# RWKV-7 chunk algebra as 32x32 blocks, 64-column states and a new VectorE order

## The edit

- Every product within a chunk (scores, powers, inverse, and what is made from them) is issued chunk by chunk, as a 32x32 tile at the chunk's own partitions (q), rather than as a 128x128 matrix over a group. A group's result is then 32 columns wide, and one ScalarE or VectorE instruction covers all three groups.
- rbx and rkx, the keys spread over the chunks with zeros between, are gone; the chunk's rows are chosen by its partitions.
- The head states, updates and steps hold 64 columns (both heads on 128 partitions) where they held 128; the initial states are turned once for all pairs.
- The old inverse update and the squaring of the turned power share a matmul of 64 columns and one VectorE addition.
- VectorE's order: the norm of the pair before (in halves of the reciprocal), rw_keep and the bonus stand between the levels of a pair; the reciprocal of the key norm (in thirds) and pro_kk stand between the state steps; the updates of the three groups are read out together once all are made.
- ScalarE and VectorE each copy a part of the turned inputs. The loop over the first two pairs is written out.

```diff
...
+        rtok = sb("rtok", [P, 3, 3, P], L)
+        rsb = sb("rsb", [P, 2, 2, 3, 4 * C], L)
+        rpl = sb("rpl", [P, 2, 2, 3, C], L)
+        rtq = sb("rtq", [P, 2, 2, 3, 3, C], L)
+        rgh = sb("rgh", [P, 2, 3, P], L)
         rmt = sb("rmt", [P, NCH, P], L)
-        rnw = sb("rnw", [P, NCH, P], L)
+        rnw = sb("rnw", [P, NCH, 64], L)
         rz = sb("rz", [P, T], L)
         ryi = sb("ryi", [P, T], L)
-        rst = sb("rst", [P, 11, P], L)
-        rsi = sb("rsi", [P, P], L)
+        rst = sb("rst", [P, 11, 64], L)
...
                 t["rw_feats"].next(pe)
+                if ahead:
+                    t["rw_evac"].next(pe, 2)
                 for g, (g0, n) in enumerate(GROUPS):
                     for j, src in enumerate((rar[:, 0], rbk[:, 0], rbk[:, 1], rsh[:, 2])):
                         ins = nc.tensor.transpose(ps[0:n, 5 + g, j * P:(j + 1) * P], src[:, g0:g0 + n], K("ident"))
                 for h in range(2):
                     r = slice(64 * h, 64 * h + 64)
                     for g, (g0, n) in enumerate(GROUPS):
-                        ins = nc.tensor.matmul(ps[0:n, h, g0:g0 + n], rar[r, 0, g0:g0 + n], rbk[r, 0, g0:g0 + n], start=True, stop=True)
+                        for c, q in chunk_parts(n):
+                            tc = slice(g0 + C * c, g0 + C * c + C)
+                            ins = nc.tensor.matmul(ps[q, h, C * g:C * g + C], rar[r, 0, tc], rbk[r, 0, tc], start=True, stop=True)
                 t["rw_plain"].made(ins)
+                if not first:
+                    t["rw_out"].next(pe)
+                for h in range(2):
+                    r = slice(64 * h, 64 * h + 64)
+                    for j in range(2):
+                        for g, (g0, n) in enumerate(GROUPS):
+                            for c, q in chunk_parts(n):
+                                tc = slice(g0 + C * c, g0 + C * c + C)
+                                c0 = P * g + 64 * j
+                                ins = nc.tensor.matmul(ps[q, 2 + h, c0:c0 + 64].rearrange("p (a t) -> p a t", a=2), rbk[r, j, tc], rar[r, :, tc], start=True, stop=True)
+                    t["rw_scores"].made(ins)
             def pair(more, ahead):
...
+                def state(c):
+                    return rst[:, 9, :] if c == 8 else rnw[:, 0, :] if c == 1 else rst[:, c, :]
+                def square(level, h):
+                    for g, (g0, n) in enumerate(GROUPS):
+                        for c, q in chunk_parts(n):
+                            plain = rpl[q, level % 2, h, g, :]
+                            if level == 0:
+                                ins = nc.tensor.matmul(ps[q, 6 + h, 64 * g:64 * g + C], plain, rsb[q, 0, h, g, 0:C], start=True, stop=True)
+                            elif level < 3:
+                                ins = nc.tensor.matmul(ps[q, 6 + h, 64 * g:64 * g + 64], plain, rtq[q, level % 2, h, g, 1:3, :], start=True, stop=True)
+                            else:
+                                ins = nc.tensor.matmul(ps[q, 6 + h, 64 * g + C:64 * g + 64], plain, rtq[q, level % 2, h, g, 2, :], start=True, stop=True)
+                    t["rw_grow"].made(ins)
+                    if level == 4:
+                        return
+                    for g, (g0, n) in enumerate(GROUPS):
+                        for c, q in chunk_parts(n):
+                            turned = rtq[q, level % 2, h, g, 1, :] if level else rsb[q, 0, h, g, 0:C]
+                            ins = nc.tensor.matmul(ps[q, 2 + h, C * g:C * g + C], turned, rpl[q, level % 2, h, g, :], start=True, stop=True)
+                    t["rw_squared"].made(ins)
+                t["rw_tok"].next(pe, 2)
+                t["rw_tok_mid"].next(pe)
+                for h in range(2):
+                    t["rw_scored"].next(pe)
+                    square(0, h)
+                for h in range(2):
+                    for g, (g0, n) in enumerate(GROUPS):
+                        for c, q in chunk_parts(n):
+                            c0 = P * g + 64 * h
+                            ins = nc.tensor.matmul(ps[q, 0, c0:c0 + 64], rsb[q, 1, h, g, 0:C], rtok[q, g, 2, 64 * h:64 * h + 64], start=True, stop=True)
+                t["rw_akv"].made(ins)
+                for level in range(1, 5):
                     for h in range(2):
...
+                        t["rw_power"].next(pe)
+                        t["rw_grown"].next(pe)
+                        if level == 1 and h == 0:
+                            t["rw_q"].next(pe)
+                        square(level, h)
+                t["rw_x"].next(pe)
+                for h in range(2):
+                    t["rw_grown"].next(pe)
                     for g, (g0, n) in enumerate(GROUPS):
...
+                        for c, q in chunk_parts(n):
+                            ins = nc.tensor.matmul(ps[q, h, P * g:P * g + P], rtq[q, 1, h, g, 2, :],
+                                                   rtok[q, g, 0:2, 64 * h:64 * h + 64], start=True, stop=True)
+                    t["rw_gh"].made(ins)
+                for h in range(2):
+                    r = slice(64 * h, 64 * h + 64)
+                    t["rw_ghs_odd" if h else "rw_ghs"].next(pe)
+                    for g, (g0, n) in enumerate(GROUPS):
+                        for c, q in chunk_parts(n):
+                            nc.tensor.matmul(ps[r, 2 + c, 160 * g:160 * g + 96], rgh[q, h, g, 0:64], rsb[q, 0, h, g, C:4 * C], start=True, stop=True)
+                        for c, q in chunk_parts(n):
+                            nc.tensor.matmul(ps[r, 2 + c, 160 * g + 96:160 * g + 160], rsb[q, 0, h, g, C:3 * C], rgh[q, h, g, 64:128],
+                                             start=True, stop=False, skip_group_check=True)
+                        for c, q in chunk_parts(n):
+                            ins = nc.tensor.matmul(ps[r, 2 + c, 160 * g + 96:160 * g + 160], rsb[q, 1, h, g, C:3 * C], rtok[q, g, 2, 64 * h:64 * h + 64],
+                                                   start=False, stop=True, skip_group_check=True)
+                t["rw_mn"].made(ins)
+                for h in range(2):
+                    r = slice(64 * h, 64 * h + 64)
+                    for g, (g0, n) in enumerate(GROUPS):
+                        for c, q in chunk_parts(n):
+                            nc.tensor.matmul(ps[r, (0, 1, 6, 7)[c], C * g:C * g + C], rgh[q, h, g, 64:128], rsb[q, 0, h, g, 3 * C:4 * C],
+                                             start=True, stop=False, skip_group_check=True)
+                        for c, q in chunk_parts(n):
+                            ins = nc.tensor.matmul(ps[r, (0, 1, 6, 7)[c], C * g:C * g + C], rtok[q, g, 2, 64 * h:64 * h + 64], rsb[q, 1, h, g, 3 * C:4 * C],
+                                                   start=False, stop=True, skip_group_check=True)
+                t["rw_yi"].made(ins)
+                t["rw_yis"].next(pe)
...
                     rw_keys()
...
                         if k == 7:
                             t["unit_used"].made(ins)
                 t["rw_state"].next(pe)
-                t["rw_zs"].next(pe)
                 for c in range(NCH):
-                    ins = nc.tensor.matmul(ps[:, 4, c * C:(c + 1) * C], rst[:, c if c < 8 else 9, :], rz[:, c * C:(c + 1) * C], start=True, stop=True)
+                    for h in range(2):
+                        r = slice(64 * h, 64 * h + 64)
+                        tc = slice(C * c, C * c + C)
+                        ins = nc.tensor.matmul(ps[r, 4, tc], state(c)[r], rz[r, tc], start=True, stop=True)
                 t["rw_ys"].made(ins)
+                t["rw_bonus"].made(nc.tensor.matmul(ps[:, 0, 0:T], K("heads"), rbonus[:, :], start=True, stop=True))
+                for s2, slot in enumerate((8, 10)):
+                    ins = nc.tensor.transpose(ps[0:64, 2, P * s2:P * s2 + P], rst[:, slot, :], K("ident"))
+                t["rw_final"].made(ins)
                 if ahead:
                     s1 = take()
                     rw_piece(s1, 1, range(0, 5))
...
                 t["rw_y"].next(pe)
...
             def rw_front(first):
-                t["rw_state_turned"].next(act)
-                t["rw_state_put"].made(A(rst[:, 9, :], ps[:, 3, 0:P], ACT.Copy))
+                for g in (0, 2):
+                    n = GROUPS[g][1]
+                    t["rw_turned"].next(act, 1 if g == 0 else 2)
+                    src = ps[0:n, 5 + g, :].rearrange("p (s k) -> p s k", s=4)
+                    A(rsb[0:n, :, :, g, C:3 * C], src[:, 1:3, :].rearrange("p j (h k) -> p j h k", h=2), ACT.Copy)
+                    t["rw_tok"].made(A(rtok[0:n, g, 0:3:2, :], src[:, 0:4:3, :], ACT.Copy))
                 if not first:
                     rw_norm_root()
...
             def pair(p, more, ahead):
-                for level in range(1, 5):
-                    for g, (g0, n) in enumerate(GROUPS):
+                def power(level):
+                    for h in range(2):
                         t["rw_squared"].next(act)
...
```

(172 more changed lines are left out.)

260 lines of the change are left out of this document (61 added, 199 removed).

## The computation

```python
def rwkv7_scan(r, logw, k, v, kk, a, s0):
    def step(s, inp):
        rt, wt, kt, vt, kkt, at = inp
        sa = jnp.einsum('bhij,bhj->bhi', s, -kkt)
        s = (s * jnp.exp(wt)[:, :, None, :] + sa[..., None] * (kkt * at)[:, :, None, :]
             + vt[..., None] * kt[:, :, None, :])
        y = jnp.einsum('bhij,bhj->bhi', s, rt)
        return s, y
...
def ab_mixer(h, s_gla, s_rwkv, s_shift, w, i):
...
    ubs = (ub + w['rwkv_mu'][i] * (ub_prev - ub)).astype(f32)
...
    kk = heads(kb * w['rwkv_k_k'][i].astype(f32))
    kk = kk / jnp.maximum(jnp.sqrt(jnp.sum(kk * kk, axis=-1, keepdims=True)), 1e-12)
    kb = kb * (1.0 + (a - 1.0) * w['rwkv_k_a'][i].astype(f32))
    rh, kh, vh = heads(rb), heads(kb), heads(vb)
    yb, s_rwkv_new = rwkv7_scan(rh, heads(logw), kh, vh, kk, heads(a), s_rwkv.astype(f32))
    bonus = jnp.sum(rh * kh * w['rwkv_r_k'][i].astype(f32), axis=-1, keepdims=True) * vh
    yb = head_groupnorm(yb, w['rwkv_gn_g'][i], w['rwkv_gn_b'][i], RWKV_GN_EPS) + bonus.reshape(B, T, B_WIDTH)
    yb = yb * g
```

## Baseline

| | |
|---|---|
| time, median of 3 (us) | 1846.27 (1844.46 to 1846.88) |
| the profiled execution: own time, span (us) | 1862.97, 1861.3 |
| mean granted TensorE clock | 0.942 |
| busy in the span: PE, PEld, DVE, ACT | 93%, 71%, 20%, 14% |
| chain that ended last: PE, DVE, DMA, ACT, issue | 87%, 5%, 4%, 3%, 2% |

### Its profile

One profiled execution on the slowest core, in us unless ns is written; L12 is line 12 of the kernel. 1 busy time (PEld: TensorE's weight loads), 2 busy tenths in 40 slices (PEclk: granted clock), 3 DMA queues, 4 the chain that ended last, 5 costly groups with the idle time before them and its releaser, 6 DMA issues.

```text
span 1861.3 us, 41459 instructions
## 1 busy us (share of the span) xinstructions
PE 1729.5 (93%) x18521; PEld 1319.9 (71%) x18521; DVE 369.2 (20%) x890; ACT 258.9 (14%) x532; POOL 90.8 (5%) x113
## 2 busy tenths in 40 slices
PE   5788899887889999999999899999999999999997
PEld 3466677665667777777777677767777777677774
DVE  2323656542100000302212112100000010000002
ACT  2412221110000000211211002101011010011012
POOL 0000000006200000000000001000000000000070
PEclk9888999788899999989999896899999999999999
DMA  4121112006964334423333216699999999999995
GB/s 140 35 79 52 40 35 68 1 1 222 358 215 135 124 113 146 147 102 113 124 124 113 68 55 274 262 408 411 424 421 418 423 418 424 416 424 417 424 406 210
DMA packets 167249, 408.93 MB, mean 220 GB/s; under 512 B 9914, under 2 KB 95457, under 8 KB 167074
## 3 DMA queue, kind: packets, MB, share of 16 engines
q1 hardware_dynamic: 151398, 364.20, 51.1%
q0 software_dynamic: 10720, 35.35, 5.2%
q10 hardware_dynamic: 5084, 8.73, 1.4%
HBM read 373.30 MB, written 34.95 MB: 219 GB/s over the span
## 4 chain that ended last, share of the span: by engine, by line
PE 87%; DVE 5%; DMA 4%; ACT 3%; issue 2%; DVEq 0%; SPq 0%; ACTq 0%
PE ps L512 28%; PE ps L1028 23%; PE ps L1052 11%; PE ps L850 5%; DMA ring<-in_ffn_w 1%; PE ps L1057 1%; PE ps L640 1%; PE ps L999 1%; DMA xring<-in_moe_w 1%; PE ps L536 1%; DMA ring<-in_ab_w_out 1%; PE ps L709 1%; PE ps L619 1%; PE ps L774 1%; PE ps L762 1%
## 5 line engine op out<-in xcount | busy, mean ns | idle before, releaser
L512 PE MATMUL ps<-hT,ring 128*128 128x288 f32 x1664 | 429.4, 420 | 37.0 <-ACT gx L1189 10.9
L1028 PEld LDWEIGHTS ps<-hx,xring 128*64 128x64 f32 x11264 | 431.0, 138 | 16.5 <-issue 16.5
L1028 PE MATMUL ps<-hx,xring 128*64 128x88 f32 x11264 | 434.2, 240 | 3.3 <-issue 2.5
L512 PEld LDWEIGHTS ps<-hT,ring 128*128 128x128 f32 x1664 | 326.9, 198 | 133.9 <-issue 29.6
L1052 PE MATMUL ps<-xring,gx_ 128*32 128x512 f32 x1440 | 209.4, 593 | 2.9 <-DMA xring<-in_moe_w 2.9
L1053 PE MATMUL ps<-xring,gx_ 128*32 128x512 f32 x480 | 209.2, 593 | 0.0
L1052 PEld LDWEIGHTS ps<-xring,gx_ 128*32 128x32 f32 x1440 | 57.7, 110 | 138.8 <-issue 133.3
L1443 DVE TENSOR_TENSOR gx_<-xsil,ps 128x352 f32<-128x352 f32 (+2 forms) x48 | 23.4, 491 | 370.4 <-PE ps L1028 370.4
L850 PE MATMUL ps<-gT,ring 128*128 (+1 forms) x352 | 85.6, 406 | 0.7 <-DVE gT L1443 0.7
L850 PEld LDWEIGHTS ps<-gT,ring 128*128 128x128 f32 x352 | 66.8, 190 | 19.5 <-DVE gT L1443 1.1
L512 PE MATMUL ps<-yR,ring 128*128 128x288 f32 x256 | 66.7, 425 | 6.8 <-DVE yR L1443 6.8
(11 more groups left out here) (397 smaller groups left out, 1588.1 us busy)
## 6 DMA issues: line engine op xcount, KB each, us to landing
xring<-in_moe_w SPq DMA_DIRECT2D x128, 1408.0 KB, 10.6
xring<-in_moe_w SPq DMA_DIRECT2D x48, 1536.0 KB, 11.6
ring<-in_ret_w_in SPq DMA_DIRECT2D x24, 1024.0 KB, 5.1
ring<-in_ffn_w SPq DMA_DIRECT2D x22, 1024.0 KB, 5.4
xring<-in_moe_w SPq DMA_DIRECT2D x16, 1024.0 KB, 11.3
ring<-in_ab_w_in SPq DMA_DIRECT2D x24, 512.0 KB, 3.8
y_rows<-yx POOLq DMA_DIRECT2D x33, 352.0 KB, 23.6
x_rows<-yx POOLq DMA_DIRECT2D x33, 352.0 KB, 24.4
```

Source lines behind the costliest of these rows:

```text
L512: ins = nc.tensor.matmul(out, w[:, k, c0:c0 + m], rhs[:, k, :], start=start and k == 0, stop=stop and k == ks - 1)
L1028: ins = nc.tensor.matmul(ps[m:m + 64, bank, c0 + c * CAP:c0 + (c + 1) * CAP], w[:, x, (b0 + c) * P + m:(b0 + c) * P + m + 64], hx[:, k, :] ...
```

## Timing with the edit

Faster: a run takes 2.6% less time than it did.

| | before | after |
|---|---|---|
| median (us) | 1846.58 (1844.46 to 1854.56) | 1800.14 (1794.63 to 1801.68) |
| profiled execution: time, span (us) | 1862.97, 1861.3 | 1800.42, 1798.8 |
| mean granted TensorE clock | 0.942 | 0.940 |
| RWKV stage in the profiled execution (us) | 222.3 | 165.9 |

The change is faster: ratio 0.9735, 95% interval 0.9700 to 0.9771, 46.4 us. Executions of one kernel spread by up to 24 us, and the experiments ran on three chips, on which the kernel before had medians of 1847.3 to 1851.4 us. So the stage's length is the sharper measure of the parts, and the medians say whether it arrives. Each stage length is that of one profiled execution: a difference of 3 or 4 us between two stages is not shown to be clear of noise.

A forecast was written before the change was run, and what follows sets the result against it. It took a chain alternating between TensorE and VectorE as the bound. Savings of 12 us a pair less 1 for more matmuls, times four pairs, gave 44; less 2 for the clock, 42 saved: 1804 us, 8 in 10 within 1780 to 1832.

The forecast's parts named there:

- the chain alternates between TensorE and VectorE: Whole RWKV pair: TensorE alone is not the bound, busy 49.5 of 56 us in one pair, VectorE 35.
- the masks and the spread keys: Ahead of the levels: masks cut from 3.27 to about 1.3 us (saves 2), key spreading and masks ahead dropped (1).
- the hidden norm: Norm of the pair before, moved between the levels: saves the about 5 us in which the next level waits, each pair.
- the key norm's reciprocal between the state steps: VectorE work moved between the state steps; the prediction's sum has no term for it.
- the smaller tiles: TensorE issues about twice the matmuls; most new ones overlap on different rows, so a cost of 1 us a pair net.
- the shorter copies and additions: In the levels: shorter level copies and additions save 2 us a pair.
- The overlap that the prediction read from the scores: Score records on alternating 64-row halves ended in 2.45 us, less than their lengths one after another, so tiles on different rows overlap.
- read-out and steps: Read-out with half-width states, 2.17 us before, saves 1 us a pair; smaller state steps save 1.
- 2 us off for the clock: Sparser TensorE work may keep the clock low in more pairs, as in the last: 2 us less saved in all.
- passed all of the stage's gain on: The four pairs' 44 us all reach the kernel's time, since later stages follow in order.

## Looking back

### Why the prediction was right, and where its steps were off

The main cause, outright: TensorE computes four chunks' 32x32 products side by side on different tiles of its array, where it multiplied whole 128x128 matrices of which three quarters were masked away. Over the four pairs its busy time on scores, powers, inverse and the two products that use them (akv, gh) fell from 113.7 to 59.4 us. With VectorE's old order put back in the changed kernel the RWKV stage was still 35.5 us shorter than before (186.8 for 222.3); the new order, on top of the form, gives the other 20.9 (165.9). The overlap is what makes the small tiles cheap: one squaring of one head took 0.50 us before (two 128x128 products of 0.22 and a 32x32 one of 0.06), it takes 0.16 as nine spread tiles, and nine on one tile take 0.60. So without overlap the form would have lost: with one more copy of the small products the kernel took 1857.4 us when the copy lay on the chunks' own tiles and 1922.9 when it lay on one tile. Those 65.5 us are more than the 46.4 that the change won, so a kernel whose tiles did not overlap would take about 1866 us by this sum (1800.1 + 65.5, an estimate, which takes the price of a copy as that of the products themselves), slower than before.

By step of the prediction:

- It said 1804 us, 42 saved, within 1780 to 1832; 1800.1 us was measured, 46.4 saved. Direction and size were right. That the number came so near is in part luck: the stage won 56.4 us where the sum had about 42, and the time won 10 less than the stage.
- It said that the chain alternates between TensorE and VectorE. That held. TensorE was still idle for a third of the last pair after the change (27.1 us busy of 42.0).
- It took the masks and the spread keys at 3 us a pair. In the second pair the stretch from the transposes until the inverse's start value is made fell from 8.9 to 4.6 us. The scores, 1.29 us for 2.45, gave a part. The number of instructions gave little: with twelve mask instructions again, and the copies of the powers and the additions into the inverse split by group too, the median stayed at 1800.2 us, and the stage was 4.1 us longer. Width is what is left: the masks of the scores, 1.15 us for 3.27 and still 1.65 as twelve instructions, cover 768 columns where they covered over 2048 (eight of 256, and narrow ones).
- It said that the next level (of the rounds of squaring that build the inverse) waits about 5 us for the norm, and took the hidden norm at that in each of four pairs. That step was too large. Three pairs have a norm before them, not four, and the last pair's own norm still ends the stage. VectorE was busy with it that long, but in the kernel before TensorE waited for it only 2.1, 0 and 1.2 us, as it had products of its own to do. With nothing changed in the kernel before but the norm, keep and bonus (what VectorE sets aside of this pair before the next one's inputs overwrite it) put between the levels, the stage was 3.2 us shorter and the time unchanged (ratio 1.0019): TensorE then waited 1.9 us for VectorE before the last level in two pairs, and in one its clock fell behind that. In the changed kernel the small products are through before the norm is: put ahead of the levels again there, the norm, keep and bonus made TensorE wait 10.2 us in three pairs, and lengthened the stage by 10.9 us and the time by 9.8. So the hiding is worth most of that only together with the new form.
- It gave the key norm's reciprocal between the state steps nothing. All of the order beyond the norm is worth 10.1 us of the stage (186.8 with the whole order undone, 176.7 with the norm's alone); no run took the reciprocal by itself.
- It charged the smaller tiles 1 us a pair net. This step had the wrong sign: TensorE's busy time on these products fell by 13.6 us a pair (54.3 / 4). With VectorE's old order put back in the changed kernel, the second pair's levels still took 8.8 us for 12.7, 3.9 less; how much of it is the tiles and how much the shorter copies and additions, which the prediction took at 2 us a pair, no run tells apart. The overlap that the prediction read from the scores was real, but it priced the new tiles and left out what the old 128x128 products cost that they replaced, 0.22 us each (two records). Two errors of opposite sign, the norm and the tiles, cancelled in part.
- It took read-out and steps at 2 us a pair. The read-out gave 1.0 (1.17 for 2.17), the narrower steps nothing: at full clock one step with the projection piece behind it takes 1.2 us in both kernels. In the first pair the eight steps take 12.7 us for 9.9, as the clock was low in the first of them. The same four projection records of 288 columns, in the chain of the changed kernel, at the lower and at the full clock (1.2 and 2.4 GHz):

```profile
228.11 2.02 PE ps L637 x4
...
235.62 1.03 PE ps L637 x4
```

- It took 2 us off for the clock in all. The stage's mean went from 0.90 to 0.75, and in the first pair's steps alone it cost about 3 us. Just before, in levels and read-out, TensorE had been busy for 17.2 of 23.2 us, with many waits; no run here held the clock up, so the whole price is not measured.
- It passed all of the stage's gain on. The stage won 56.4 us, the medians 46.4. The profiled execution before was itself 16 us above its median, partly in the retention stage, whose length moves with the granted clock. Before and after, the same work (start and end, length, then busy times; the third number from the end is the clock):

```profile
736.00:1113.00 377.00, 367.26 (x1517) 279.70 (x1516) 78.67 (x124) 56.91 (x86) 8.75 (x12) 0.95 0.32 107
```

```profile
681.00:1052.00 371.00, 361.26 (x1518) 275.20 (x1516) 78.81 (x124) 56.85 (x86) 8.73 (x12) 0.97 0.33 109
```

  In the old form with the norm put between the levels it ran in 365.0 us at 0.99. So the two profiled spans (62.5 us apart) overstate the gain. Everything behind the RWKV stage took 1436.4 us in the profiled execution before, 1428.7 in the changed kernel's and 1418.3 in that of the old form with the norm between the levels. Whether the 10 us are something that the change costs in later stages, or this spread between executions, is open.

The Trainium skill, "TensorE: Matmul & The Clock Gate", Part 3, "Packing small matmuls", says that matmuls on different 32x32 tiles of the array run at the same time. The trace agrees: nine took 0.16 us spread and 0.60 us on one tile. "TensorEngine Tiling (Array Packing)", "Restrictions and Gotchas", in the Trainium skill says that different row tiles cannot access the same PSUM bank at the same time. Here the measurement decides otherwise: the four row tiles of a level all write one bank, on different partitions, and those are the nine of 0.16 us, so sharing the bank did not put them one behind the other as sharing a tile did.

### What to carry to other kernels

Block-diagonal products are worth issuing block by block when each block sits on its own partitions for input and output, so that neighbours use different tiles; price them from the start-to-start time of a set, not from one record, and price what they replace too. Before crediting a merged or hidden VectorE instruction, look at how long the next engine really waits for it, and at where the work that is moved will make it wait instead: splitting merged instructions in three cost 4 us of a 166 us stage, and the same move of the norm between the levels was worth 3 us of the stage where TensorE had work of its own meanwhile and 11 where it had not. When a dense stage turns into short bursts, look at the granted clock of the large matmuls that stand between them.

### What the runs showed of the hardware that was not expected

The small matmuls seem to outrun their own issue. TensorE's waits in the changed kernel's stage hold 11.1 us put down to issue (waiting for nothing that the profile shows):

```profile
PE ps L695 <- issue: 3.3, 3, 1.8
PE ps L702 <- issue: 3.2, 3, 1.4
PE ps L714 <- issue: 2.4, 2, 1.8
```

The numbers are the total, how often, and the longest; three more lines have 0.8, 0.8 and 0.6 us. The same view of the kernel before has none. The label alone proves little: with the norm put ahead of the levels again a wait of 4.4 us has it that ended with VectorE's norm. But 10.5 of the 11.1 us fall inside a set of small products, behind the first one to eleven of its records, where the program waits for nothing. The instruction queue moved 0.80 MB in 49 packets for 0.54 MB in 33. With the products issued three times it moved 1.31 MB, and these waits were 36.7 us. With the products issued twice they were 19.4 us when the copy was spread, and 0.5 us when the copy lay on one tile, with the same number and shape of instructions. A supply of instructions that overlapped tiles overtake would look like this; no run changed the supply itself, so it is argued and not shown. It would also explain in part why one more spread copy cost 57.3 us (1857.4 - 1800.1), 14 a pair, twice what the bursts at full clock promise; the clock, at 0.68 in that stage for 0.75, may be the other part.

In the records matmuls also begin out of the issued order: with two or three neighbours in a row on one tile, the next set's first matmul begins 0.01 us before the last set's last (211.85 and 211.86 us), and the stage lost only 3.6 us.
